# Three weight slots and twelve row buffers against four weight slots and eight row buffers

**Profile.** One profiled execution on the slowest core, in us unless ns is written; L12 is line 12 of the kernel. 1 busy time (PEld: TensorE's weight loads), 2 busy tenths in 40 slices (PEclk: granted clock), 3 DMA queues, 4 the chain that ended last, 5 costly groups with the idle time before them and its releaser, 6 DMA issues. The chain is left out here.

```text
span 2216.6 us, 17110 instructions
## 1 busy us (share of the span) xinstructions
PE 1523.5 (69%) x5266; PEld 877.6 (40%) x5266; DVE 1453.5 (66%) x3161; ACT 326.8 (15%) x777; POOL 989.2 (45%) x1059
## 2 busy tenths in 40 slices
PE   8988600478755469775764887466666655889997
PEld 7447600223334246323532543164532232655453
DVE  1236899788788855888786568978987666143101
ACT  1220100111111111111111111011310000123101
POOL 0001477677755555776556567643455441000000
PEclk9989855798766679987666989677587777899998
DMA  7336999999999999999999999999999999663771
GB/s 265 78 122 224 400 408 409 392 409 410 391 403 397 404 404 380 407 409 397 396 405 405 391 403 403 398 399 390 326 366 400 399 399 398 226 229 114 257 275 56
DMA packets 268532, 761.67 MB, mean 344 GB/s; under 512 B 21310, under 2 KB 46605, under 8 KB 267802
## 3 DMA queue, kind: packets, MB, share of 16 engines
q0 software_dynamic: 147456, 536.94, 61.7%
q1 hardware_dynamic: 120986, 223.64, 28.3%
HBM read 757.88 MB, written 2.62 MB: 343 GB/s over the span
## 5 line engine op out<-in xcount | busy, mean ns | idle before, releaser
L924 POOL DMA_INDIRECT ROWS<-in_peer_u,IDX x512 | 484.4, 946 | 435.3 <-DVE ROWS L969 288.1
L969 DVE SCALAR_TENSOR_TENSOR ROWS<-ROWS,XP 128x1024 f32<-128x1024 f32 x512 | 607.7, 1218 | 50.1 <-DMA ROWS<-in_peer_u,IDX 42.5
L924 POOL DMA_INDIRECT ROWS<-in_peer_v,IDX x512 | 490.3, 958 | 308.2 <-DVE XP L973 111.2
L973 DVE SCALAR_TENSOR_TENSOR XP<-ROWS,GATE,XP 128x1024 f32<-128x1024 f32 x316 | 406.4, 1286 | 194.2 <-DMA ROWS<-in_peer_v,IDX 189.4
L288 PE MATMUL bank<-ring,XT 128*128 128x512 f32 (+6 forms) x928 | 402.3, 591 | 58.0 <-DMA ring<-in_ffn_w_up 30.5
L288 PE MATMUL bank<-ROWS,DG 128*128 128x512 f32 x774 | 377.4, 645 | 80.8 <-DMA ROWS<-in_peer_v,IDX 75.1
L288 PEld LDWEIGHTS bank<-ring,XT 128*128 128x128 f32 x928 | 188.8, 214 | 251.4 <-issue 183.1
L288 PEld LDWEIGHTS bank<-ROWS,DG 128*128 128x128 f32 x774 | 156.1, 207 | 295.0 <-issue 185.7
L288 PE MATMUL bank<-XT,ring 128*128 128x128 f32 (+2 forms) x1504 | 203.3, 300 | 37.6 <-DMA ring<-in_w_in 20.0
L288 PEld LDWEIGHTS bank<-XT,ring 128*128 128x128 f32 (+1 forms) x1504 | 195.2, 204 | 49.9 <-DMA ring<-in_w_in 21.0
L371 POOL TENSOR_TENSOR stat<-stat,CN 128x1 f32<-128x1 f32 x6 | 3.3, 550 | 338.7 <-DVE stat L1827 136.2
(11 more groups left out here) (385 smaller groups left out, 1488.8 us busy)
## 6 DMA issues: line engine op xcount, KB each, us to landing
ring<-in_peer_w_q SPq DMA_DIRECT2D x16, 2048.0 KB, 19.1
ring<-in_ple_w_gate SPq DMA_DIRECT2D x10, 2048.0 KB, 19.4
ring<-in_ffn_w_gate SPq DMA_DIRECT2D x8, 2048.0 KB, 22.0
ring<-in_ffn_w_up SPq DMA_DIRECT2D x7, 2048.0 KB, 19.3
ring<-in_a_w_in SPq DMA_DIRECT2D x6, 2048.0 KB, 10.1
ring<-in_w_in SPq DMA_DIRECT2D x6, 2048.0 KB, 26.6
ring<-in_ffn_w_down SPq DMA_DIRECT2D x6, 2048.0 KB, 30.1
ROWS<-in_peer_u,IDX POOLq DMA_INDIRECT x512, 12.7
```

What stands on the lines that cost most here:

```text
L924: G.indirect_dma_start(ROWBUF[slot(n, c)][:, :], None, tables[table], bass.IndirectOffsetOnAxis(IDX[:, tt, c:c + 1], axis=0)).then_inc(row ...
L969: V.scalar_tensor_tensor(row, row, 1.0, XP[:, :], ALU.mult, ALU.mult, accum_out=ACTV[:, tt, c:c + 1]).then_inc(row_used, 1)
L973: V.scalar_tensor_tensor(XP[:, :], row, gate, XP[:, :], ALU.mult, ALU.add).then_inc(row_used, 1)
```

**Starting point.**

| what | us |
| --- | --- |
| time, median of 3 runs (2221.78 to 2225.7) | 2225.03 |
| the profiled execution's own time | 2218.32 |
| its span | 2216.6 |
| TensorE busy in it | 1523.5 |
| VectorE busy in it | 1453.5 |
| GpSimd busy in it | 989.2 |

**Reference program.**

```python
def peer_ffn(x, w_q, sub_keys, u, v):
    ...
    s = jnp.einsum('thcd,hcnd->thcn', q, sub_keys).astype(jnp.float32)
    s1, i1 = lax.top_k(s[:, :, 0], K)
    s2, i2 = lax.top_k(s[:, :, 1], K)
    ...
    gates = jax.nn.softmax(top_s, axis=-1).astype(x.dtype)
    ...
        ub = jnp.take(u, eb, axis=0)
        act = jax.nn.gelu(jnp.einsum('thkd,td->thk', ub, xb), approximate=False)
        vb = jnp.take(v, eb, axis=0)
        return jnp.einsum('thk,thkd->td', gb * act, vb)
```

**Modification.** Two constants change. `RING`, the number of weight slots, goes from 3 to 4; `SLOTS`, the number of row buffers, from 12 to 8. A weight slot has the size of four row buffers, so the memory used stays the same. `MORE`, the weight slots made of row buffers for the last tile, goes from 3 to 2 by it, and so the last tile has six slots as before. In passes 1, 3 and 5 four of every eight rows are TensorE's.

```diff
-SLOTS = 12
+SLOTS = 8
 VECTORS = 13
 DIAGS = 4
...
-RING, SLOT = 3, 4096
+RING, SLOT = 4, 4096
 BANKS = 6
 MORE = SLOTS * D // SLOT
```

**Outcome.** The kernel now needs 2.4% more time.

The changed kernel took 2278.05 us (median of 8 runs, 2268.82 to 2283.87) against 2224.78 us for the kernel before beside it: a ratio of 1.0243 (of the means), with a 95% interval of 1.0223 to 1.0264. It is slower by some 53 us. One of the eight executions of the kernel before took 5314 us and is left out of the ratio. The profiled execution took 2289.25 us, with a span of 2287.5 us, 70.9 us more than the span of before.

The account below looks back on a forecast made before the run. The prediction took transfers to bound the kernel where the change acts: 2225 us, less 5 for weights moved early, plus 18 for rows lost in attention stretches, gave 2238 us, range 2210 to 2280.

Parts of the forecast that it names:

- That transfers bound the kernel: From 200 to about 1870 us transfers run full near 400 GB/s; time changes only where the transfer engines are not full.
- the sum: Whole kernel: 2225 us, less 5 for weights moved early, plus 18 for rows lost in attention stretches, gives 2238 us.
- That eight buffers stop the gathers at VectorE's pauses: Attention stretches: VectorE pauses over about 10 us, not 16, stop gathers; one to two rows lost per 40 us, 18 us.
- The other side's case: Shorter landing times let eight rows keep transfers full; only early 2 MB and part of the dip count: 2217 us; faster 0.31.
- The 5 us from 2 MB that a fourth weight slot takes early: At 160 to 200 us, a fourth slot takes 2 MB more, leaving an estimated 5 us less to move later.
- the window that was named: 160 to 200 us, where only 98 GB/s is moved: ring slots full, gathers not begun; the 5 us gain was expected here.
- the dip at 1600 to 1640 us: At 1600 to 1640 us the rate falls to 326 GB/s; it might yield a few us more gain.
- That the last tile's time should stay: In the tail, the last tile has six weight slots either way, so its time should stay.

**Why the prediction had the direction and not the size.**

**The outcome and its cause.** The change cost 53 us, and the prediction said 13 (2238 us, with an upper bound of 2280). The cost is the four row buffers: with them alone taken away the kernel took 2282.8 us against 2220.9. GpSimd issues the gathers in order, in eight passes of 128, into buffers that are free only when their rows have been used. In passes 2, 4 and the other even ones VectorE uses all rows; in passes 1, 3 and 5 TensorE uses half of them. There TensorE takes its rows in runs of four, and in passes 3 and 5 it also leaves them for up to 8.4 us at a time to do query and score products. With eight buffers GpSimd then waits (140 us for TensorE in all, 90 before), everything issued lands, and the transfers slow down or stand still (16 GB/s for 4 us behind one block). With eight buffers kept, and TensorE's runs and blocks of products cut short, the kernel took 2234.1 us, against 2278.1 with long ones. Shorter runs alone brought the stretches in which TensorE does rows alone from 361 to 367 GB/s back to 402 to 409; the stretches with products, at 355 and 358, came back only when the blocks were split as well (389 and 388).

**That transfers bound the kernel, so that only time with idle transfer engines counts:** right. In the two profiled executions passes 1 to 5 lack 72 us of transfer time at their former rates; the spans differ by 70.9 us.

**The step that failed** is that the sum had VectorE as the only engine that frees rows. It left out the term of the three shared passes, in which TensorE takes half of the rows. That term measured 55 us of the 71 between the profiled executions (404, 399 and 401 GB/s before, 363, 366 and 364 after): some 35 us in stretches of rows alone, 16 us in stretches with blocks of products, 5 us at the start of pass 1. It could have been looked for: the waits of before had GpSimd waiting 90.2 us for TensorE, with a longest wait of 9.2 us. Those waits cost almost nothing then. Twelve buffers at about 1.3 us a row hold an estimated 15 us of transfers; eight hold about 10, less what is being used.

**That eight buffers stop the gathers at VectorE's pauses, 18 us in the attention stretches (640 to 760, 1040 to 1160 and 1440 to 1560 us, where VectorE has most other work):** the place was wrong, and the size there too. The same attention work lacks 1.2 us in pass 2, 2.4 us in pass 4 and nothing in pass 6, about 4 us in all. Passes 2 and 4 as a whole lack 5.4 and 11.1 us, some 10 us of it before their attention work begins. That the two together come near to 18 us is luck. What VectorE does at the beginning of these passes was not changed in any run, so the cause of that part stays open; with TensorE's runs and blocks cut short these two passes stayed at 388 and 387 GB/s.

**The other side's case, that eight rows still keep the transfers full because landing gets shorter:** half right. Landing did get shorter (10.5 to 6.8 us for table v), and with rows taken in turns of one the stretches of rows alone ran at 402 to 409 GB/s with eight buffers. It fails at longer runs and pauses.

**The 5 us from 2 MB that a fourth weight slot takes early:** the bytes were moved early. Up to the first gather 158 GB/s over 208.6 us were moved before, 33.0 MB, and 167 GB/s over 209.7 us after, 35.0 MB. Most of it came from 120 to 160 us (106 to 137 GB/s) and none from 160 to 200 us, the window that was named (98 before, 88 after). A gain in time is not shown: with three weight slots in place of four, at eight rows, and one weight slot fewer for the last tile, the median was 5 us higher, within the intervals. Nor did the dip at 1600 to 1640 us give anything: it moved with its pass, which ran at 371 GB/s before and at 374 after.

**That the last tile's time should stay:** off by 12 us to the good side (367.3 to 355.3 us from the last gather to the end), while the passes with unchanged rates grew by 18 us (3.3, 7.3 and 7.7). Since the rate stayed at 400 GB/s in the last pass, more bytes were moved ahead of the last gather and fewer after it (at 212 and 202 GB/s, some 6 MB fewer); most of this cancels.

**What to carry to other kernels.**

The depth that a queue of buffers filled in order needs goes by the longest pause of any engine that frees them, not by the mean rate. As an estimate, multiply the pause by the rows per microsecond and add the rows in use: 9.2 us at 1.28 us a row are 7.2 rows, and with about two in use that is nine. Ten rows lost 10 us here and eight lost 62. This fits these runs and was not tested as a rule; it also leaves out that long turns on one engine cost as well when the queue is short. Before taking buffers away, list every consumer and look at its longest block of other work and at how many rows it takes in a turn; a wait of the issuer that costs nothing today shows how much of the depth is being used. Where depth can't be had, cutting the consumer's blocks short and sharing rows out evenly did nearly the same here (2234.1 us against 2221.8). Look at a run's stretches and not only at its time: turns of one gave back the stretches of rows alone and lost much of that elsewhere.

**What was not expected of the hardware.**

One gather of 512 KB takes 0.94 us on GpSimd and follows the one before after 0.30 us where nothing is waited for, so issues come 1.25 us apart, while the full rate of 409 GB/s takes 524288 bytes in 1.28 us. GpSimd is only 3% faster than the transfers, so by these two numbers a queue that has run dry hardly fills up again while the gathers alone have the full rate. The 0.94 us are not the transfer, which lands 6.8 to 12.7 us after the issue (medians). On that, the Trainium skill, page "Perfetto Trace Analysis", section "DMA Instruction — SWDGE (GPSIMD)", says that the profiler's end of such an instruction is when the descriptors have been generated and not when the data has moved; this case's rows agree (0.94 us on the engine, 6.8 us or more to landing).
